# Weight sums made by accumulating transfers: a load cut in two, and another order of the sums

## The diff under test

The second load of a unit, `v`, is cut in two halves with a semaphore each. The first half, which S3 adds to, is asked for right behind `u`, when the prior unit's S3 piece is read; the other half is asked for last, when the prior S4 piece is read. S3's sum waits for the first half alone. The fixed order of GpSimd's sums is no longer unit by unit: a function estimates, in block products, when each sum can begin, and the list is sorted by that.

```diff
--- before.py
+++ after.py
@@ -95,7 +95,7 @@
     return NF + q
 
 
-ORD, PLACE, FREED, PIECES, SEQ, SUMMED = {}, {}, {}, {}, [], []
+ORD, PLACE, FREED, PIECES, SEQ = {}, {}, {}, {}, []
 for _p in range(2 * U_D):
     FREED[_p] = (False, _p // 2 + 1)
 _p = 2 * U_D
@@ -109,8 +109,6 @@
 
 for _lo, _hi, _qs in STAGES:
     SEQ += list(range(_lo, _hi)) + [down_pair(_q) for _q in _qs]
-    SUMMED += [(_i, _x) for _i in range(_lo, _hi) for _x in (S3, S2, S1, A22)]
-    SUMMED += [(down_pair(_q), _x) for _xs in ((S3, S2), (S1,), (A22,)) for _q in _qs for _x in _xs]
 LAST_Q = NQ - 1
 
 
@@ -135,6 +133,22 @@
 
 
 GATES = (A11, A12, A22, S3, S2, S1, S4)
+
+
+def ready(j, x):
+
+    prior = prior_of(j)
+    if x == A22:
+        return ORD[j, S2] - 5
+    if x == S1:
+        return ORD[j, A11] - 5
+    two = (ORD[prior, S3] - 3 if prior is not None else ORD[NF - 1, A11] + 2 if j > 1 else 0)
+    if x == S3:
+        return two
+    return min(max(two + 2.5, ORD[j, A11] - 6), ORD[j, S2] - 5.5)
+
+
+SUMMED = sorted(((_j, _x) for _j in SEQ[1:] for _x in (S3, S2, S1, A22)), key=lambda f: ready(*f))
 
 
 def gate_form(q, x):
@@ -289,6 +303,7 @@
         pv_ld = [sem(f"pair_v_loaded{b}") for b in range(3)]
         fhi, flo, fdone, first_sum = sem("piece_hi"), sem("piece_lo"), sem("product_done"), sem("first_weights_combined")
         sec_ld = [sem(f"second_loaded{b}") for b in range(3)]
+        pw_ld = [sem(f"pair_b12_loaded{b}") for b in range(3)]
         t_sum = {x: [sem(f"weights{x}_summed{b}") for b in range(3)] for x in (S1, S2, S3, A22)}
         s_done, s_last, fyhi, fylo = sem("tokens_combined"), sem("last_tokens_combined"), sem("forms_hi"), sem("forms_lo")
         p1_cp, p12_cp, p13_cp = sem("first_copied"), sem("second_copied"), sem("third_copied")
@@ -330,7 +345,7 @@
             r, second = raws[b], seconds[b]
             u, v = pairs[j, 0], pairs[j, 1]
             if x == S3:
-                pool.wait_ge(pv_ld[b], 16 * loads_of(j))
+                pool.wait_ge(pw_ld[b], 16 * loads_of(j))
                 out, block = r[:, 1, 0:PIECE], v[:, PIECE:UNIT]
             elif x == S2:
                 pool.wait_ge(sec_ld[b], 16 * sums_of(j))
@@ -455,13 +470,16 @@
                 else:
                     sp.wait_ge(flo, max(ORD[prior, A12], ORD[prior, S1]) + 1)
                 sp.dma_start(raws[b][:, 0, :], pairs[j, 0]).then_inc(pu_ld[b], 16)
+                if prior is not None:
+                    sp.wait_ge(flo, ORD[prior, S3] + 1)
+                sp.dma_start(raws[b][:, 1, 0:PIECE], pairs[j, 1][:, 0:PIECE]).then_inc(pw_ld[b], 16)
                 if j > 0:
                     if prior is not None:
                         sp.wait_ge(flo, ORD[prior, A22] + 1)
                     sp.dma_start(seconds[b], pairs[j, 0][:, 0:PIECE]).then_inc(sec_ld[b], 16)
                 if prior is not None:
-                    sp.wait_ge(flo, max(ORD[prior, S3], ORD[prior, S4]) + 1)
-                sp.dma_start(raws[b][:, 1, :], pairs[j, 1]).then_inc(pv_ld[b], 16)
+                    sp.wait_ge(flo, ORD[prior, S4] + 1)
+                sp.dma_start(raws[b][:, 1, PIECE:UNIT], pairs[j, 1][:, PIECE:UNIT]).then_inc(pv_ld[b], 16)
 
             sp.wait_ge(fdone, ORD[NF - 1, S4] + 1)
             sp.dma_start(wfin[:], w_final).then_inc(fin_ld, 16)
@@ -1486,6 +1504,7 @@
             b11, b21, b12, b22 = (blocks(r[:, a, b * PIECE:b * PIECE + PIECE]) for a in range(2) for b in range(2))
             pool.wait_ge(mlo, KD)
             pool.wait_ge(pu_ld[raw_of(0)], 16)
+            pool.wait_ge(pw_ld[raw_of(0)], 16)
             pool.wait_ge(pv_ld[raw_of(0)], 16)
             pool.tensor_tensor(FIRST[S1], b12, b11, ALU.add).then_inc(first_sum, 1)
             pool.wait_ge(first_sum, 1)
@@ -1498,7 +1517,7 @@
             for x in SUMS:
                 combine_tokens(pool, 0, x, s_done, 0)
 
-            for j, x in SUMMED[4:]:
+            for j, x in SUMMED:
                 sum_weights(pool, j, x)
 
 
```

## The program it belongs to

```python
def conv_ffn(hn, w_ffn_in, conv_w, conv_b, w_ffn_down):      # D_MODEL 1024, D_FF 2816
    u, v = jnp.split(hn @ w_ffn_in, 2, axis=-1)
    up = jnp.pad(u, ((0, 0), (1, 1), (0, 0)))
    L = u.shape[1]
    uc = conv_b
    for t in range(3):
        uc = uc + up[:, t:t + L] * conv_w[t]
    return (jax.nn.gelu(uc) * v).astype(hn.dtype) @ w_ffn_down

h = h + token_mixer(rmsnorm(h, norm_mix), ...)
h = h + conv_ffn(rmsnorm(h, norm_ffn), w_ffn_in, conv_w, conv_b, w_ffn_down)
return rmsnorm(h, norm_final)
```

## Where the time went without the edit

| | |
|---|---|
| time, median of 3 runs (lowest to highest) | 1295.42 us (1294.99 to 1298.27) |
| profiled execution: time, span | 1296.31 us, 1294.5 us |
| granted TensorE clock, mean | 0.978 |
| PE busy | 1224.2 us, 95% |
| DVE busy | 791.4 us, 61% |
| ACT busy | 529.2 us, 41% |
| POOL busy | 124.7 us, 10% |
| chain that ended last | PE 69%, DMA 12%, DVE 11%, ACT 3% |

### Its profile

How to read it: one execution, slowest core, us unless ns; L and a number is a source line. 1 busy time by engine, 2 the same in 40 slices (tenths; PEclk the granted TensorE clock), 3 DMA queues, 4 the chain that set the end, 5 groups by cost and what they waited for, 6 DMA issues and landing times.

```text
span 1294.5 us, 18438 instructions
## 1 busy us (share of the span) xinstructions
PE 1224.2 (95%) x6989; PEld 1112.7 (86%) x6989; DVE 791.4 (61%) x1186; ACT 529.2 (41%) x832; POOL 124.7 (10%) x140
## 2 busy tenths in 40 slices
PE   5999999999999999999999979988989989989987
PEld 5999999899999988888888869878979979969975
DVE  7593584585476463322323877856766765866777
ACT  5452343344245151222222455525525525525554
POOL 0000000000000000000001212212212212212120
PEclk8999999999999999999999989989989989999999
DMA  4311201111111112121141157666757756756772
GB/s 167 133 49 34 78 33 49 61 49 49 61 32 49 41 58 65 59 72 65 49 179 65 41 123 158 134 154 132 152 133 151 157 132 134 154 140 142 166 160 98
DMA packets 46225, 128.09 MB, mean 99 GB/s; under 512 B 5072, under 2 KB 5328, under 8 KB 46160
## 3 DMA queue, kind: packets, MB, share of 16 engines
q1 hardware_dynamic: 27152, 92.29, 21.4%
q0 software_dynamic: 18432, 33.56, 16.3%
q10 hardware_dynamic: 576, 1.38, 0.3%
HBM read 115.67 MB, written 3.15 MB: 92 GB/s over the span
## 4 chain that ended last, share of the span: by engine, by line
PE 69%; DMA 12%; DVE 11%; ACT 3%; issue 2%; DVEq 2%; POOL 0%; SPq 0%; ACTq 0%; POOLq 0%
PE ps L1529 43%; PE ps L1772 13%; DMA raw<-in_pairs 10%; PE ps L1626 3%; DVE ring L1248 3%; PE ps L1566 3%; PE ps L1855 2%; DVE gf L1350 2%; DMA tb<-raw 1%; PE ps L1619 1%; DVE h L1235 1%; PE ps L1636 1%; PE ps L1554 1%; DVEq L1356 1%; DVE cb L1312 1%
## 5 line engine op out<-in xcount | busy, mean ns | idle before, releaser
L1529 PE MATMUL ps<-hn,ring 128*128 128x256 f32 (+1 forms) x2544 | 461.8, 337 | 0.3 <-DVE hn L935 0.3
L1529 PEld LDWEIGHTS ps<-hn,ring 128*128 128x128 f32 x2544 | 387.6, 190 | 46.7 <-issue 0.7
L1772 PE MATMUL ps<-af,ring 128*128 128x384 f32 x1848 | 341.8, 345 | 45.7 <-DVE h L1235 24.1
L1772 PEld LDWEIGHTS ps<-af,ring 128*128 128x128 f32 x1848 | 333.4, 195 | 54.0 <-DVE h L1235 25.8
L1855 PE MATMUL ps<-ring,gf 128*128 128x512 f32 x693 | 158.9, 390 | 2.5 <-DVE ring L1248 1.6
L906 DVE TENSOR_TENSOR ring<-raw,ring 128x1024 fp32r<-128x1024 f32 x68 | 83.2, 1224 | 119.2 <-ACT ring L486 114.8
L1855 PEld LDWEIGHTS ps<-ring,gf 128*128 128x128 f32 x693 | 129.7, 188 | 30.4 <-DVE ring L1248 3.0
L725 ACT ACTIVATE ring<-raw 128x512 fp32r<-128x512 f32 x164 | 96.9, 623 | 47.6 <-DMA raw<-in_pairs 42.0
L1248 DVE TENSOR_TENSOR ring<-raw,ring 128x512 fp32r<-128x512 f32 x164 | 106.7, 685 | 5.3 <-ACT ring L725 5.0
L535 ACT ACTIVATE sig<-ps 128x768 f32<-128x768 f32 x36 | 29.2, 812 | 179.9 <-PE ps L1529 179.9
L1248 DVE TENSOR_TENSOR ring<-tb,ring 128x512 fp32r<-128x512 f32 x64 | 43.8, 688 | 70.2 <-ACT ring L725 70.0
(11 more groups left out here) (168 smaller groups left out, 1224.5 us busy)
## 6 DMA issues: line engine op xcount, KB each, us to landing
raw<-in_units SPq DMA_DIRECT2D x68, 512.0 KB, 3.4
raw<-in_pairs SPq DMA_DIRECT2D x66, 512.0 KB, 4.8
raw<-in_pairs POOLq DMA_DIRECT2D x64, 256.0 KB, 5.2
tb<-in_pairs SPq DMA_DIRECT2D x32, 256.0 KB, 3.4
tb<-raw POOLq DMA_DIRECT2D x32, 256.0 KB, 3.4
tb<-in_pairs POOLq DMA_DIRECT2D x32, 256.0 KB, 4.3
strips<-in_strips SPq DMA_DIRECT2D x4, 896.0 KB, 4.5
x_in<-in_x_s SPq DMA_DIRECT2D x4, 512.0 KB, 5.4
```

The lines of the kernel that those rows point to most:

```text
L1529: ins = pe.matmul(out, w if stationary_w else x, x if stationary_w else w, start=start and i == 0, stop=stop and i == 2)
L1772: ins = pe.matmul(ps[:, bank, 0:HALF], ring[:, p, a, k * P:(k + 1) * P], af[:, x, b, k, :], start=first and k == 0 and j == 0, stop=k == H ...
```

## Measured

Run time went down by 1.0%.

The kernel takes 1281.8 us (median of 5 runs, 1281.66 to 1282.88), against 1295.42 us before. The ratio is 0.9895, 95% interval 0.9869 to 0.9921: 13.6 us faster, about half of the 26 us that were forecast. The profiled span fell from 1294.5 to 1279.9 us, 14.6 us.

What follows compares the result with a forecast made beforehand. TensorE was taken to bound the feed-forward part; 18 to 23 us (stage starts), 4 to 8 (inside stages) and 5 to 9 (clock), less 5 to 8 (new waits), made about 26 us: 1269 us, 8 in 10 between 1255 and 1286.

Steps and rivals of the forecast that it cites:

- its four terms: Stage starts 18 to 23 us, inside stages 4 to 8, clock 5 to 9, less 5 to 8 for new waits.
- What bounds: Feed-forward part: TensorE bounds and is nearly full; its small idle time comes from ScalarE's fixed-order weight copies waiting for sums.
- The third wait that the prediction laid to the same cause: TensorE's 4.9 us idle for an update of v, said to look late for the same reason as the other waits.
- Stage starts, 18 to 23 us: Start of four later stages: S2 lands at about 853 to 855, TensorE's 5.9 us wait shrinks to 0 to 1.5 us.
- Inside the stages, 4 to 8 us: Within stages: S1 no longer has to follow S3 and S2 in GpSimd's queue, saving 4 to 8 of 13.1 us.
- Clock, 5 to 9 us: Granted clock fell behind two of the gaps, some 1.5 us each; six gaps fewer return 5 to 9 us.
- The deduction of 5 to 8 us for new waits: Taken off for waits behind removed ones: stage starts still need VectorE's h updates, added issues and smaller transfers share DMA engines.
- The way to a slower kernel: GpSimd stands at a sum ordered ahead of one wanted first, delaying 22 units' copies: about 1303 us; slower: 0.07.

## Looking back

### Why the prediction was right in direction and half off in size

The main cause of the gain is the early place of the first half of v in SyncE's queue, and the main cause of the shortfall is the sorted order of the sums at the stage starts. With the cut load and the old order of sums the kernel took 1274.26 us against 1296.0 us before on the same chip (ratio 0.9825); with the same cut and the half left in the old place it took 1294.78 us against 1295.14 us (ratio 0.9977); with the sorted order and v loaded whole and last it took 1319.03 us against 1296.0 us (ratio 1.0183). The whole change has 1281.8 us against 1295.42 us, ratio 0.9895. With the cut load and one sum per stage moved in the sorted list, so that S2 of a stage's first unit stands ahead of its neighbour's S3, it took 1268.73 us (ratio 0.9789).

**The forecast** was 1269 us, between 1255 and 1286. The 1281.8 us lie inside, near the slow end, but not because the parts came true: the largest one, 18 to 23 us at the stage starts, gave 3.7 us, and it was the width of the range and a deduction of 5 to 8 us that held the total. The middles of its four terms also add up to 27 us, not 26.

**What bounds: right.** TensorE was taken to be held by ScalarE's and VectorE's fixed order, where a weight copy that waits for a sum holds up the PSUM work behind it. In the kernel before, TensorE waited 24.1 us for h at four stage starts and 13.1 us for the copy of v. In every variant these waits and the time moved together: 24.1 and 13.1 us at 1295, 27.8 and 9.4 us at 1295 (the half in the old place), 20.4 and 5.9 us at 1282, 9.8 and 10.2 us at 1274, 10.6 and 6.8 us at 1269, 28.3 and 5.5 us at 1319, where 25.4 us for another update of v came on top. The third wait that the prediction laid to the same cause, 4.9 us for an update of v, is for the most part one wait of 4.56 us in the first stage, behind a ring copy that stood 7.23 us for a sum; the change left it (4.73 us).

**Stage starts, 18 to 23 us: this term failed.** The prediction let S2 follow S3 as soon as the second load was in, so that its sum lands at 853 to 855 us and each wait shrinks to 0 to 1.5 us. S3 was indeed issued 10 us earlier (840.79, not 850.81). But S2's sum landed only at 858 us and the four waits fell by 3.7 us. The sorted list puts S3 of the stage's second unit between S3 and S2 of the first, at each of the four starts. GpSimd issues its list in order: it stood 10.61 us until that S3 could go at 852.26, whose load had been asked for at 846.71, and S2 went out behind it at 852.88. The estimate that sorts the list goes by block products already taken from the prior unit; it knows nothing of SyncE's queue, which at this stage start asks for four loads of two units between 845.38 and 846.71, the neighbour's last. With S2 put ahead it went out at 847.36, the four waits were 10.6 us and the kernel took 1268.73 us: 27.3 us under the 1296.0 us of before, the size that was forecast for the change as it stood. The diff had the sort in it and the order could have been written out.

**What stays of the stage starts goes with shared transfers.** With S2 put ahead of the neighbour's S3 its sum took 7.14 us to land with the DMA engines 0.91 busy; in the kernel before it was 3.35 us at a share of 0.55, while TensorE stood idle. With the cut load alone it was 7.20 us. A duration from a quieter moment was put into a crowded one. S2 landed at 854.50 us even so, within the forecast 853 to 855, and 4.8 us sooner than before; but TensorE had also finished the work ahead 1.3 us sooner, so the wait at this start fell by 3.5 us, from 5.89 to 2.38 us. The Trainium skill (DMA: Bandwidth & Descriptors, Issuing engines are not separate DMA queues) says that transfers started by the scalar, sync or gpsimd engine run on the same 16 DMA engines and interleave. The traces agree: with loads of SyncE issued between 844.81 and 847.39 us, a sum of GpSimd issued at 847.36 took twice as long as in the kernel before. That these loads are the reason was not tried apart.

**Inside the stages, 4 to 8 us: the size was right, the reason was not.** The waits for the copy of v fell by 7.2 us, from 13.1 to 5.9 us, and 312 matmuls run in one piece where the second stage had been cut in three. With the cut load alone these waits are 10.2 us, so both parts of the change have a share in it. The reason given was that S1, which needs no S3, no longer follows S3 and S2 in GpSimd's queue. In the kernel before, TensorE's gap of 2.11 us up to 894.64 did end behind such an S1, issued at 886.97 and landed at 893.55, but in the sorted list S1 of units 2 to 21 still stands behind both sums of its unit. What changed is that S3 of a unit now stands ahead of A22 of the unit before it, and A22 has to wait until the S2 piece of its unit is read. GpSimd's issues around the third unit of the second stage, before (A22 of the second unit, then S3, S2 and S1 of the third):

```profile
877.06 0.88 POOL L346 DMA_DIRECT2D tb<-in_pairs  x1 [5.54 <-DVE ring L1248]
877.59 1.23 POOL L346 DMA_DIRECT2D raw<-in_pairs  x1
...
886.37 0.89 POOL L346 DMA_DIRECT2D tb<-raw  x1 [7.54 <-DMA raw<-in_pairs]
886.97 1.19 POOL L346 DMA_DIRECT2D raw<-in_pairs  x1
```

and after (S3 of the third unit, A22 of the second, S2 and S1 of the third):

```profile
868.92 0.88 POOL L361 DMA_DIRECT2D raw<-in_pairs  x1 [1.91 <-DMA raw<-in_pairs]
871.73 0.86 POOL L361 DMA_DIRECT2D tb<-in_pairs  x1 [1.93 <-DVE ring L1266]
874.46 0.89 POOL L361 DMA_DIRECT2D tb<-raw  x1 [1.87 <-DMA raw<-in_pairs]
878.21 0.87 POOL L361 DMA_DIRECT2D raw<-in_pairs  x1 [2.86 <-DVE ring L1266]
```

S3 goes out 8.7 us earlier, and S1 comes 8.8 us earlier behind it, where the stage itself began 1.2 us earlier. The place of S3 ahead of A22 was not tried apart from the rest of the order.

**Clock, 5 to 9 us: too high, since it was tied to gaps that did not go.** TensorE's busy time fell by 3.0 us. Over the 7.2 us after the idle 4.96 us at the second stage's start the granted clock is still 0.66, a mean of stretches at the lower (1.2 GHz) and the upper level (2.4 GHz):

```profile
860.80:868.00 7.20, 7.14 (x28) 7.14 (x29) 5.38 (x11) 2.37 (x5) 1.67 (x2) 0.66 0.88 204
```

With S2 put ahead (the run of 1268.73 us) the three kinds of wait add up to 22.1 us, about half of the 42.1 us before, and busy time is 1217.6 us, 6.6 us less than before.

**The deduction of 5 to 8 us for new waits** named VectorE's updates of h and shared DMA engines. (It gives their share before as 0.65 to 0.79; the rows have 0.57 to 0.79.) Shared transfers are in the trace, as S2 took 5.17 us after the change and 3.35 us before. The larger loss was another, the order of the sums: 3.7 us found at the stage starts, against 18 to 23 us, is at least 14 us missing.

**The way to a slower kernel** was named: a sum that stands in the fixed order ahead of one wanted first. It did happen, at each of the four stage starts. It did not turn the sign, since the loads gave more. With the sorted order and v loaded whole and last it did, by 23 us: the waits at the starts grew by 4.2 us, and those for the other update of v, where A22 stood behind the next unit's S3, by 20.5 us.

### What to carry to other kernels

Sort the fixed order of an in-order queue by when an item's last input arrives, and count in the place of its load in the other queue. Write the order out around each change of phase and look for an item that waits for a load asked for later than the next item's inputs; here one swap in each of four stages was worth about 13 us (1281.8 and 1268.73 us, not measured side by side), as much as the whole change. When a load is split to let a consumer start early, ask what place in the queue the split allows: here the early place gave the gain, and the smaller size alone none that the interval shows.

### What the runs showed of the hardware

The same 256 KB accumulating transfer from SBUF to SBUF took 3.35 us in the kernel before, at a DMA share of 0.55, 5.17 us after the change at 0.84, and 7.14 us when it was issued 0.4 us behind the landing of one load with others on their way, at 0.91. The share alone does not give the time: an accumulating transfer of the same size from memory took 4.47 us at 0.85 in the kernel before and 6.65 us at 0.83 with the half load in its old place. Twice an earlier start was eaten, in part or whole: S2 issued 5.5 us sooner landed 3.5 us sooner, and S3 issued 2.0 us sooner (its half load in the old place) landed no sooner, at 855.5 against 855.3 us.
